# Nineteen instead of thirteen seven-product pairs in the last convolution layer of a two-block decoder

## The edit

The table for the last convolution layer becomes the whole range from 2 to 20, so that the six pairs t = 4, 7, 10, 13, 16 and 19 go by seven products too:

```diff
 SEVEN = {f"cup{i}": range(2, 19, 2) for i in range(LAYERS2 - 1)}
-SEVEN[f"cup{LAYERS2 - 1}"] = [t for t in range(2, 21) if t % 3 != 1]
+SEVEN[f"cup{LAYERS2 - 1}"] = range(2, 21)
```

## What the kernel has to compute

```python
FF_DIM, CONV_W = 2816, 3
def conv_ffn(h, w_up, conv_w, conv_b, w_down):
    a = h @ w_up                                  # 256 x 1024 times 1024 x 5632
    pad = jnp.pad(a, ((0, 0), (CONV_W - 1, 0), (0, 0)))
    y = conv_b
    for j in range(CONV_W):
        y = y + conv_w[j] * pad[:, j:j + S, :]
    gate, val = jnp.split(y, 2, axis=-1)
    return (jax.nn.silu(gate) * val) @ w_down
...
    for i in range(4):
        ...
        x = x + (1.0 + g2)[:, None, :] * conv_ffn(h, ff_w_up[i], ff_conv_w[i], ff_conv_b[i], ff_w_down[i])
    return rmsnorm(x, final_g)
```

## Where the time went without the edit

| | us |
|---|---|
| three runs | 2433.35, 2439.34, 2443.92 (median 2439.34) |
| profiled execution, first to last instruction (its span) | 2434.2 |
| PE busy | 2370.4 |
| DVE busy | 1734.9 |
| ACT busy | 545.8 |

### One profiled run, no edit

How to read it: one execution, slowest core, us unless ns; L and a number is a source line. 1 busy time by engine, 2 the same in 40 slices (tenths; PEclk the granted TensorE clock), 3 DMA queues, 4 the chain that set the end, 5 groups by cost and what they waited for, 6 DMA issues and landing times.

```text
span 2434.2 us, 42574 instructions
## 1 busy us (share of the span) xinstructions
PE 2370.4 (97%) x16592; PEld 2072.2 (85%) x16592; DVE 1734.9 (71%) x3600; ACT 545.8 (22%) x1399; POOL 118.4 (5%) x214
## 2 busy tenths in 40 slices
PE   8998999999999999999999899999999999999998
PEld 4477999655669998999999599999789998899998
DVE  5856887447668876668986469977848986666773
ACT  2232010126420102203211322212222212203210
POOL 0000001000000000000110001111001110000000
PEclk9999999999999999999999999999999999999999
DMA  6233557531136565446876158874237875444442
GB/s 246 106 113 136 208 203 266 207 116 36 61 107 251 210 242 206 156 156 226 296 274 243 50 184 291 297 260 167 101 104 295 300 271 199 161 151 146 168 152 88
DMA packets 124340, 453.53 MB, mean 186 GB/s; under 512 B 13952, under 2 KB 16128, under 8 KB 123648
## 3 DMA queue, kind: packets, MB, share of 16 engines
q1 hardware_dynamic: 95136, 339.22, 39.6%
q0 software_dynamic: 29024, 111.75, 12.9%
HBM read 449.87 MB, written 1.05 MB: 185 GB/s over the span
## 4 chain that ended last, share of the span: by engine, by line
PE 76%; DVE 15%; DMA 4%; issue 3%; ACT 2%; DVEq 0%; SPq 0%; ACTq 0%
PE pair L595 49%; PE bank L595 26%; DMA adat<-adaw_dram 3%; DVE adat L2090 3%; DVE arena L2034 1%; DVE att_s L1947 1%; DVE arena L1818 1%; DVE arena L1824 1%; DVE arena L1942 1%; DVE arena L1820 1%; DVE arena L1822 1%; DVE arena L2036 1%; DVE rstd L1719 1%; DVE h L1722 1%; PE bank L875 1%
## 5 line engine op out<-in xcount | busy, mean ns | idle before, releaser
L595 PE MATMUL pair<-h,ring 128*128 128x256 f32 (+1 forms) x2992 | 537.7, 337 | 9.4 <-issue 5.7
L595 PEld LDWEIGHTS pair<-h,ring 128*128 128x128 f32 x2992 | 476.3, 191 | 56.6 <-issue 7.5
L595 PEld LDWEIGHTS bank<-arena 128*128 128x128 f32 (+2 forms) x3064 | 336.8, 185 | 51.0 <-issue 21.5
L595 PE MATMUL bank<-arena 128*128 128x128 f32 (+3 forms) x3064 | 364.3, 280 | 16.0 <-ACT arena L1400 11.5
L595 PE MATMUL pair<-arena 128*128 128x128 f32 (+5 forms) x2986 | 352.2, 283 | 3.4 <-ACT arena L1372 2.1
L595 PE MATMUL pair<-arena,ring 128*128 128x128 f32 (+1 forms) x2412 | 340.2, 299 | 6.0 <-issue 4.6
L595 PEld LDWEIGHTS pair<-arena 128*128 128x128 f32 (+3 forms) x2986 | 316.8, 186 | 31.9 <-issue 21.4
L595 PEld LDWEIGHTS pair<-arena,ring 128*128 128x128 f32 x2412 | 316.4, 192 | 23.9 <-issue 6.5
L2090 DVE CUSTOM_DVE_ANT_0 adat<-adat,crow,cols 128x1024 f32<-128x1024 f32 x192 | 244.2, 1278 | 53.5 <-DMA adat<-adaw_dram 53.4
L595 PE MATMUL pair<-ring,h 128*128 128x512 f32 (+2 forms) x704 | 265.8, 534 | 3.3 <-issue 2.1
L595 PE MATMUL bank<-arena,ring 128*128 128x128 f32 x2016 | 244.3, 277 | 0.1
(11 more groups left out here) (256 smaller groups left out, 2251.8 us busy)
## 6 DMA issues: line engine op xcount, KB each, us to landing
ring<-stream_dram SPq DMA_DIRECT2D x638, 512.0 KB, 4.5
adat<-adaw_dram POOLq DMA_DIRECT2D x192, 512.0 KB, 5.1
arena<-gmrows_dram POOLq DMA_DIRECT2D x2, 2560.0 KB, 11.0
arena<-cmpw_dram POOLq DMA_DIRECT2D x1, 2112.0 KB, 9.6
x<-x_in_dram SPq DMA_DIRECT2D x2, 512.0 KB, 4.6
arena<-mem_in_dram SPq DMA_DIRECT2D x1, 1024.0 KB, 9.0
arena<-gmws_dram POOLq DMA_DIRECT2D x2, 512.0 KB, 13.0
out_dram<-h SPq DMA_DIRECT2D x4, 256.0 KB, 2.3
```

The lines of the kernel that those rows point to most:

```text
L595: return nc.tensor.matmul(out, lhsT, rhs, start=start, stop=stop)
```

## A guess before measuring

PE bound the stage before; after, DVE's 7.10 us iteration would: 14 stalls of 17.4 us in all, less 3.96 saved on PE, give +13.5 us on the 2439.3 median, 2452.8 us (range 2445 to 2461).

## Measured

Run time went up by 0.59%.

The changed kernel takes 2453.58 us in the median of 8 runs (2447.57 to 2459.64); the kernel before takes 2441.82 in the median of 8 (2433.28 to 2443.92). The ratio is 1.0059 with a 95% interval of 1.0045 to 1.0074: **slower by 0.59%**, some 14 us; the interval reaches from 11.0 to 18.1 us, and the two medians lie 11.8 us apart. 13.5 us were forecast.

What follows compares the result with a forecast made beforehand.

Steps and rivals of the forecast that it cites:

- PE's saving: Last convolution's up projection: six more pairs go by seven products instead of whole, 3.96 us less on PE.
- DVE's iteration: Conv loop of a seven-product pair on DVE: 7.10 us, 0.85 us more than PE's 6.25.
- D(2): Start of DVE's iteration for pair 2, put at 2231.28 us, 0.20 after PE ends that pair.
- Pair 7's start: First pair on PE to wait for DVE to free its banks: 2256.88 us, a stall of 0.79 us.
- The two sets of moving sums: Down projection's sums on DVE in iterations 8 and 16: each lengthens the iteration by 2.79 us.
- The banks as the place of the wait: PE stalls until DVE's combination (L1874) frees two banks; if only weight sums bound, the shift would be +12.2 us.
- rival B: PE's clock falls in the new gaps: small form 2455.5 us, chance 0.08; in full some 2523 us, chance 0.02.
- upper bound: Shift of 12.2 to 13.7 us as long as DVE sets the pace; 13.5 was taken.
- The stalls to be counted: On PE from the seventh pair on: about 14, most of 0.85 us, two near 3.6, some 17 us in all.
- Rival A: DVE keeps up at 6.25 us or less an iteration and PE's saving stays: 2435.4 us, chance 0.07.
- Copy and combination alone: Evacuation of PSUM, 0.27 and 1.54 us in each 6.25: DVE would keep pace, sum -4.0 us.
- The 0.61 for slower by over 0.5%: Chance given to the whole kernel being slower by over 0.5% (12.2 us); same 0.37, faster 0.02.

Runs made afterwards that it cites:

- r4: Changed kernel with two of the four weight sums of each last-layer seven-product pair left out: stage 118.81 us, 205.4 us from pair 2 to the end.
- r1: The changed kernel profiled again without edit: stage 138.21 us, 224.9 us from pair 2 to the end.
- r3: Changed kernel without the down projection's moving sums in the iterations of pairs 8 and 16: stage 130.81 us, 217.4 us to the end.
- r2: Changed kernel with three pairs of PSUM banks instead of two for last-layer seven-product pairs: stage 132.77 us, 223.1 us to the end.
- r5: Changed kernel with DVE's combination ahead of the weight sums in the last layer: stage 120.53 us; whole runs 2436.64 us, 0.9985 of the kernel before.
- r8: Kernel before, its thirteen seven-product pairs kept, with the combination ahead of the weight sums in the last layer: stage 122.73 us, 209.3 us to the end.

## Review

### Why the prediction held, and where it did not

**PE's saving** (3.96 us): r4 has the same pairs without stalls and takes 122.73 - 118.81 = 3.92.

**DVE's iteration** (7.10): measured 7.08, and once 7.38, where ACT's first tap for pair 11 came 0.3 us later than for the others; over 16 iterations the two deviations cancel. Why the tap came late there is open; it did so in r1 and, with the clock at 1.00 throughout, in r3 as well. D(2) was forecast 6.45 us after pair 2's start and measured at 2240.43, 6.46 after it. Pair 7's start was forecast 32.05 after it, measured 32.00. The two sets of moving sums: 2.79 each forecast; in r3, which lacks them, pairs 11 and 19 come 2.8 us sooner behind the pair ahead.

**The banks as the place of the wait**: right as to place, and right that the place does not matter much: r2 moves it and keeps nearly all of the loss. But the profile did not put the waits down to L1874, as the prediction said it would; they stand as "issue". Who wanted to settle it by the releaser's name alone would have called the step wrong.

**What failed: the clock.** The forecast's sum had PE's clock at 1.00 throughout; its fall in the new gaps was rival B, in a small form, with a chance of 0.08. It fell behind both long gaps in both profiles of the changed kernel, which the prediction had named as a sign of being wrong. The rows that I weighed (630 to 640 with many short waits) have gaps of 1.7 us at most, not of 3.4. B was priced at 2.65 us for pair 19, and nothing for pair 11. Measured: pair 19 took 1.70 us longer than 6.25, of which 0.83 was covered: 0.9; in r1 2.76, less 0.83: 1.9. Pair 11's delay was covered, as worked out. Stage and forecast differ by 14.38 - 13.45 = 0.93 us, and this term is 0.87 of them. The shift of the stage, 14.38 and in r1 15.48 us, thus lies above the 13.7 that the prediction gave as its upper bound. The stalls to be counted were fewer too: 11 in the list instead of 14, as the slow pairs take in those behind them.

**Rival A** fell by the argument given: the wait of 0.73 us stands in every late iteration of the changed kernel, and with it DVE's iteration stays above 6.25. r5 shows that this wait was the very thing on which the rival hung, and that it goes by another order, not by itself.

**Evacuation, and matmuls back to back.** Copy and combination alone would have fitted, as the prediction worked out; r2 and r4 show what did not. A third pair of banks took 0.6 us off the time to the end, less other work on the engine that evacuates took off 18.3. The Trainium skill (TensorEngine Tiling, PSUM Bottleneck) says that the copy out of PSUM may become the bound when tiling makes TensorE faster; here it was the engine's other work. The granted clock of 0.50 behind the long gaps cost the stage 0.9 us in one profile and 1.9 in the other. The Trainium skill (Perfetto Trace Analysis, Matmul Optimizations) says that matmuls should run back to back; these two figures agree with it, while the gaps of 0.6 us in r3 left the clock at 1.00.

**The size in whole runs**: 2452.8 us forecast, 2453.58 measured. That the two agree to 0.8 us is luck: the forecast stood on a median of 2439.34 from three runs, where eight give 2441.82, and the medians moved by 11.8 us instead of 13.5. The 0.61 for slower by over 0.5% is not settled by these runs either, as the interval begins at 0.45%; what shows the size is the stage.

### What to carry to other kernels

Before work is moved from a busy engine to one with holes, add up one iteration of the receiving engine, with its waits, and set it against the iteration of the giving engine: a share of busy time over the kernel (71% here) says nothing about that. An excess of 0.85 us an iteration is harmless for as many iterations as the buffers between the engines hold, and costs its full amount after that (with two pairs of banks the first wait came at pair 7, with three at pair 11); a cheaper iteration now and then (a whole pair) pays it back. And look at what the receiving engine waits for within the iteration: putting independent work into that wait was worth 0.82 us a pair, nearly all of the 0.83 that were missing.

### What the runs showed that was not expected

The clock fell to its lower level behind gaps of 3.4 us in four cases of four, and in r2 behind 2.52, 3.38 and 1.89; behind the gaps of 0.6 us of r3, one every 7.1 us, it stayed at 1.00 for the stage, and also behind the 1.47 us in r5. The length of the gap alone does not tell these apart: in the trace of before the clock fell at 1360, and the longest gaps on PE in the 20 us ahead of that were 1.10 and 0.73 us. And a stage of 123 us repeats to a hundredth of a microsecond (before and r8) while the stages ahead of it differ by 11 us from profile to profile: an effect too small for whole runs can be read from one stage of a trace, as long as PE's clock stays at 1.00 in it. Where it fell, the same stage differed by 1.1 us between two profiles.
